# Two fixed experts at the head of the first expert stage, and five smaller rearrangements

### What does this kernel compute?

```python
hf = modulate(rms_norm(x, g_ffn), mod[:, 3], mod[:, 4])       # 512 x 1024
logits = hf @ w_router + b_router                             # 32 experts
top_val, top_idx = lax.top_k(logits, 4); gates = softmax(top_val)
u = xb @ w1[e] + b1[e]                                        # 1024 x 2048, for the tokens of e
act = glu * sigmoid(1.702 * glu) * (lin + 1)
y = act @ w2[e] + b2[e]                                       # 1024 x 1024
x = x + mod[:, 5] * sum_j(gates[j] * y_j)
...
xbc = silu(conv5(xbc))          # second block, 12 groups of 128 channels
x = layer_norm(alpha * x + gate * (mix @ w_out)) * g + b      # before the second mixture
```

### What was edited?

Experts 0 and 1 always come first, with 2 blocks each, so their identity is known before the router has run; 8 of their 12 chunks are requested during the router, 5 at the start of the turning stage and 3 in the choosing stage. In each later pair the light rank comes before the heavy one. The first router turns raw rows and applies the norm's rate to the logits; the stage that normed rows in front of it is gone, and normed rows are stored for the gather from the logits stage. The combining stage requests all 16 gathers at once and sums the bias and two of the four expert rows on TensorE. The layer norm takes its sums from the output projection's additions, gets its gain and bias loaded ahead, and squares, roots and scales tile by tile. GpSimd convolves all 12 groups.

```diff
-BY_RANK1 = [6] + [4] * 4 + [3] * 10 + [2] * 12 + [1] * 4 + [0]
+FIXED1 = 2
+BY_RANK1 = [2] * FIXED1 + [6] + [4] * 4 + [3] * 10 + [2] * 10 + [1] * 4 + [0]
+AHEAD1 = 8
...
+def in_turn(by_rank, fixed=0):
+    n = sum(x > 0 for x in by_rank) - fixed
+    ranks = [*range(fixed)] + [fixed + x for i in range((n + 1) // 2) for x in dict.fromkeys((n - 1 - i, i))] if fixed else \
+        [x for i in range((n + 1) // 2) for x in dict.fromkeys((i, n - 1 - i))]
...
-            for c in range((DS + SG * SN) // P):
+            for c in range(DXBC // P):
...
-                    if t == 2 and 1 <= head <= conv_ops:
-                        convolve(head - 1)
...
+def turn_raw(core, k, name, b, prefetch, x_rows):
...
+                    mm = pe.transpose(psum[:, m, t * P:(t + 1) * P], k.x[:, t, m * P:(m + 1) * P], k.ident[:])
...
+def logits_of_raw(core, k, name, b, r, width, loaded, xn, rows):
...
+                ins = engine.activation(xn[:, t], k.x[:, t], ACT.Copy, scale=b.rates[:, t:t + 1])
...
+            act.wait_ge(s.xn_made, TX)
+            store_rows(k, xn[:], rows)(act)
...
+                step.later(dve.scalar_tensor_tensor(out=r.logits[:, t], in0=psum[:, 1, t * 32:(t + 1) * 32],
+                                                    scalar=b.rates[:, t:t + 1], in1=c.offset[:], op0=ALU.mult, op1=ALU.add))
...
+def choose_first(core, k, r, oneh, mask, ring):
...
+            for j in range(AHEAD1 - 3, AHEAD1):
+                ring.load_ahead(sync, j)
...
+class FirstWeights:
...
+    def load_ahead(self, sync, j):
+        turn = j // self.PER
+        self.load(sync, j, self.of(slice(turn, turn + 1), j % self.PER)).then_inc(self.k.ahead_landed[turn], 16)
...
+            if turn * per + c < AHEAD1:
+                engine.wait_ge(k.ahead_landed[turn], weights.ahead_of(turn))
...
+                e = ranks[turn] if turn < FIXED1 else \
+                    sync.value_load(r.order[0:1, ranks[turn]:ranks[turn] + 1], min_val=0, max_val=E1 - 1)
...
+                    if j >= AHEAD1:
+                        weights.load(sync, j, weights.of(ds(e, 1), c)).then_inc(landed[turn % 2][c], 16)
...
+def combine(core, k, name, r, y_rows, rows, top, bias, x_rows):
...
+                    pool.indirect_dma_start(b.got[:, t, j], None, y_rows,
+                                            bass.IndirectOffsetOnAxis(ap=r.dest[:, i:i + 1], axis=0))\
+                        .then_inc(first[t] if j < by_tensor else rest[t], 16)
...
+                for j in range(by_tensor):
+                    for c in range(D // BANK):
+                        mm = pe.matmul(sums_ps[:, t, c * BANK:(c + 1) * BANK], b.shares[:, t, j],
+                                       b.got[:, t, j, c * BANK:(c + 1) * BANK], start=False, stop=j == by_tensor - 1)
...
+                def before(engine):
+                    load(engine)
+                    for j in range(AHEAD1 - 3):
+                        ring.load_ahead(engine, j)
...
+                act.activation(b.junk[:], k.x[:, t], ACT.Square, bias=b.means[:, t:t + 1],
+                               accum_out=b.squares[:, t:t + 1]).then_inc(s.squared, 1)
```

More of the change, by code:

```diff
@@ L456, in _ @@
             dve.wait_ge(s.vector_step, step.count)
[L459 to L482, removed]
 def to_features(core, k, name, groups, prefetch=None):
@@ L1708, in first_mixer, with project_out @@
         project_out(core, k, "out1", lambda t, i: m.mix[:, t, i * P:(i + 1) * P], MIX1, args.w_out[0], k.rows1, 1.0)
-def project_out(core, k, name, mix, width, w_out, rows, alpha, gain=None):
+def project_out(core, k, name, mix, width, w_out, rows, alpha, gain=None, norm=None):
     kc = width // P
@@ L1738, in add, with norm_rows_after, places_by_rank @@
             return dve.scalar_tensor_tensor(out=k.x[:, t, cols], in0=k.x[:, t, cols], scalar=alpha, in1=bank,
-                                            op0=ALU.mult, op1=ALU.add)
+                                            op0=ALU.mult, op1=ALU.add,
+                                            **({"accum_out": k.x_sums[:, n, t:t + 1]} if norm else {}))
+        def norm_rows_after(sync, i, slot):
+            if i == 0:
+                view = core.ring.slots[:, slot].rearrange("p k n -> p (k n)")
+                for j, row in enumerate(norm):
+                    sync.dma_start(view[:, j * D:(j + 1) * D], on_all(row)).then_inc(k.norm_loaded, 16)
         project_split(core, k, name, chunks, add, extra=("gate_loaded",), vector_only=True,
                 loads=lambda sync, s: sync.dma_start(b.gate[:], on_all(rows[0:1, 2 * D:3 * D]))
-                .then_inc(s.gate_loaded, 16))
-def places_by_rank(core, k, name, r, oneh, mask, layout, experts, top, static_rows, over, tiles):
+                .then_inc(s.gate_loaded, 16), after=norm_rows_after if norm else None)
+    return len(chunks) % SLOTS
+def places_by_rank(core, k, name, r, oneh, mask, layout, experts, top, static_rows, over, tiles, stored, fixed):
     nc, psum = core.nc, core.psum
@@ L1756, in places_by_rank @@
     E = experts
-    with buffers(core, pos=[P, TX, E], count=[E, 1], key=[E, 1], keys=[E, E], greater=[E, E], rank=[E, 1], has=[E, E],
+    with buffers(core, pos=[P, TX, E], first=[E, 1], count=[E, 1], key=[E, 1], keys=[E, E], greater=[E, E], rank=[E, 1], has=[E, E],
                  layout=[E, 2, E], picked=[E, 2, E], mine=[E, 2], rest=[E, 1], full=[E, L // RB], more=[E, 1], shift=[E, 1],
@@ L1889, in load_router, with _, keep @@
     return go
+def turn_raw(core, k, name, b, prefetch, x_rows):
+    psum = core.psum
+    by_scalar = (2, 5)
+    with buffers(core, junk=[P, D], sums=[P, TX], roots=[P, TX], warm=[P, 1]) as c, \
+            stage(core, name, "turned", "kept", "warmed", "squared", "rooted", "rated") as (block, s):
+        @block.sync
+        def _(sync):
+            prefetch(sync)
+        @block.tensor
+        def _(pe):
+            for m in range(DC):
+                for t in range(TX):
+                    mm = pe.transpose(psum[:, m, t * P:(t + 1) * P], k.x[:, t, m * P:(m + 1) * P], k.ident[:])
+                mm.then_inc(s.turned, 1)
+        def keep(engine, m):
+            engine.wait_ge(s.turned, m + 1)
+            scaled_copy(engine, b.turned[:, m, :], psum[:, m, :], m, lambda m: k.scale1f[:, m:m + 1], None).then_inc(s.kept, 1)
+        @block.scalar
+        def _(act):
+            act.dma_start(x_rows.rearrange("(t p) d -> p t d", p=P), k.x[:]).then_inc(k.x_stored, 16)
+            act.activation(c.warm[:], k.eps[:, 0:1], ACT.Sqrt).then_inc(s.warmed, 1)
+            for t in range(TX):
+                if t:
+                    act.wait_ge(s.squared, t)
+                act.activation(c.junk[:], k.x[:, t], ACT.Square, accum_out=c.sums[:, t:t + 1]).then_inc(s.squared, 1)
+                if t >= 2:
+                    keep(act, by_scalar[t - 2])
+            act.wait_ge(s.squared, TX)
+            act.activation(c.roots[:], c.sums[:], ACT.Sqrt, scale=1.0 / D, bias=k.eps[:, 0:1]).then_inc(s.rooted, 1)
+            act.wait_ge(s.warmed, 1)
+        @block.vector
+        def _(dve):
+            for m in range(DC):
+                if m not in by_scalar:
+                    keep(dve, m)
+            dve.wait_ge(s.rooted, 1)
+            dve.reciprocal(b.rates[:], c.roots[:]).then_inc(s.rated, 1)
+            dve.wait_ge(s.rated, 1)
+            dve.wait_ge(s.kept, DC)
@@ new lines, in logits_of_raw, with scaled_rows, _ @@
+def logits_of_raw(core, k, name, b, r, width, loaded, xn, rows):
+    psum, turned = core.psum, b.turned
+    groups = P // 32
+    by_scalar = TX // 2
+    with buffers(core, partial=[P, L], products=[P, DC, width], products_sum=[P, width], offset=[P, width]) as c, \
+            stage(core, name, "summed", "kept", "joined", "shift_summed", "offset_summed", "xn_made", "vector_step") as (block, s):
+        def scaled_rows(engine, t):
+            if engine.engine == mybir.EngineType.Activation:
+                ins = engine.activation(xn[:, t], k.x[:, t], ACT.Copy, scale=b.rates[:, t:t + 1])
+            else:
+                ins = engine.tensor_scalar(xn[:, t], k.x[:, t], b.rates[:, t:t + 1], None, ALU.mult)
+            ins.then_inc(s.xn_made, 1)
+        @block.tensor
+        def _(pe):
+            pe.wait_ge(k.router_loaded, loaded)
+            for kc in range(DC):
+                g = kc % groups
+                mm = pe.matmul(psum[g * 32:(g + 1) * 32, 0, :], b.w[:, kc, :], turned[:, kc, :], start=kc < groups,
+                               stop=kc >= DC - groups)
+            mm.then_inc(s.summed, 1)
+            pe.wait_ge(s.shift_summed, 1)
+            pe.matmul(psum[:, 2, 0:width], k.ones[:], c.products_sum[:], start=True, stop=True).then_inc(s.offset_summed, 1)
+            pe.wait_ge(s.kept, 1)
+            for t in range(TX):
+                mm = pe.matmul(psum[:, 1, t * 32:(t + 1) * 32], c.partial[:, t * P:(t + 1) * P], k.join[:], start=True,
+                               stop=True)
+            mm.then_inc(s.joined, 1)
+        @block.scalar
```

(131 more changed lines are left out.)

218 lines of the change are left out of this document (95 added, 123 removed).

### What does the profiler show before the change?

How to read it: one execution, slowest core, us unless ns; L and a number is a source line. 1 busy time by engine, 2 the same in 40 slices (tenths; PEclk the granted TensorE clock), 3 DMA queues, 4 the chain that set the end, 5 groups by cost and what they waited for, 6 DMA issues and landing times. The chain is left out here.

```text
span 2641.3 us, 43783 instructions
## 1 busy us (share of the span) xinstructions
PE 2162.1 (82%) x18060; PEld 1223.0 (46%) x18060; DVE 1044.6 (40%) x1992; ACT 736.8 (28%) x1868; POOL 255.9 (10%) x219
## 2 busy tenths in 40 slices
PE   3989779749998998888889886599979976693895
PEld 2965256633333343333333332488856634572442
DVE  2235455442222222222222222646167678434343
ACT  3223445221111110111111110244156658411222
POOL 0000000000000000000000001100089540000001
PEclk8999889959999899998998997799989995795897
DMA  6356710238999999999999996522000011301995
GB/s 221 112 197 235 283 55 1 74 143 337 421 421 420 415 420 421 421 422 422 421 421 421 421 421 251 169 80 96 1 1 1 1 65 64 136 5 59 417 418 201
DMA packets 147195, 628.03 MB, mean 238 GB/s; under 512 B 34420, under 2 KB 65396, under 8 KB 93240
## 3 DMA queue, kind: packets, MB, share of 16 engines
q1 hardware_dynamic: 118728, 579.76, 54.2%
q0 software_dynamic: 8064, 29.36, 2.9%
q10 hardware_dynamic: 20208, 16.15, 1.9%
HBM read 591.85 MB, written 33.38 MB: 237 GB/s over the span
## 5 line engine op out<-in xcount | busy, mean ns | idle before, releaser
L2156 PE MATMUL psum<-w,x 128*32 128x512 f32 x5184 | 622.0, 628 | 112.7 <-DMA w<-in_w_mlp 103.7
L2156 PEld LDWEIGHTS psum<-w,x 128*32 128x32 f32 x5184 | 163.7, 113 | 511.0 <-issue 340.2
L2316 DVE TENSOR_TENSOR u<-psum,x 128x512 f32<-128x512 f32 x81 | 56.0, 692 | 715.9 <-PE psum L2156 715.9
L739 PE MATMUL psum<-high 128*128 128x512 f32 (+3 forms) x832 | 293.0, 352 | 38.2 <-DVE low L761 38.2
L2165 PE MATMUL psum<-w,act_turned 128*32 128x256 f32 x5184 | 299.9, 384 | 4.3 <-DMA w<-in_w_mlp 4.0
L739 PE MATMUL psum<-high,low 128*128 128x512 f32 (+3 forms) x832 | 292.2, 351 | 0.0
L739 PE MATMUL psum<-low,high 128*128 128x512 f32 (+3 forms) x832 | 292.0, 351 | 0.0
L2165 PEld LDWEIGHTS psum<-w,act_turned 128*32 128x32 f32 x5184 | 168.9, 112 | 164.1 <-issue 66.3
L761 DVE TENSOR_TENSOR low<-weight_slots,high 128x1024 fp32r<-128x1024 f32 (+3 forms) x84 | 89.3, 1067 | 262.2 <-ACT high L755 261.7
L739 PEld LDWEIGHTS psum<-high 128*128 128x128 f32 x832 | 159.1, 191 | 60.8 <-ACT high L755 37.7
L2257 ACT ACTIVATE sig<-glu 128x256 f32<-128x256 f32 x81 | 34.5, 426 | 485.1 <-DVE glu L2317 485.0
(11 more groups left out here) (503 smaller groups left out, 2809.7 us busy)
## 6 DMA issues: line engine op xcount, KB each, us to landing
w<-in_w_mlp SPq DMA_DIRECT2D x192, 2048.0 KB, 28.4
weight_slots<-in_w_ada SPq DMA_DIRECT2D x12, 2048.0 KB, 11.0
weight_slots<-in_w_mod SPq DMA_DIRECT2D x12, 2048.0 KB, 10.9
weight_slots<-in_w_in SPq DMA_DIRECT2D x9, 2048.0 KB, 8.9
gu<-in_w_gate SPq DMA_DIRECT2D x16, 1024.0 KB, 29.3
gu<-in_w_up SPq DMA_DIRECT2D x16, 1024.0 KB, 31.4
down<-in_w_down SPq DMA_DIRECT2D x16, 1024.0 KB, 30.6
weight_slots<-in_w_out SPq DMA_DIRECT2D x6, 2048.0 KB, 11.4
```

Source lines behind the costliest of these rows:

```text
L739: mm = pe.matmul(psum[:, p.group % 8, 0:p.width], *p.operands(x, weights[:, n % 2], u * QK_ + kc, kc), start=p.first and u == 0 and kc == ...
L2156: mm = pe.matmul(psum[g * RB:(g + 1) * RB, bank, :], b.turned[:, kc, q * RB:(q + 1) * RB], w[:, i, g * BANK:(g + 1) * BANK], start=kc == 0 ...
L2316: step.reach(dve.tensor_tensor(b.u[:], psum[:, bank, :], b.bias[:], ALU.add), s.biased, at + 1)
```

### What were the times without the change?

| What | us |
|---|---|
| median of 3 runs | 2644.3 |
| the profiled execution, its own time | 2643.12 |
| its span in the trace | 2641.3 |
| TensorE matmul busy | 2162.1 (82%) |
| VectorE busy | 1044.6 (40%) |
| ScalarE busy | 736.8 (28%) |
| GpSimd busy | 255.9 (10%) |
| mean granted TensorE clock, share of full speed | 0.891 |

### What was expected?

The first expert stage was taken as bound by its weight stream, then, with 8 chunks prefetched, by TensorE's own work plus residual waits. Savings of 55 + 7 + 8 + 2 = 72 us gave 2572 us, between 2540 and 2608.

### Did it help?

Run time went down by 1.6%.

The changed kernel takes 2607.1 us (median of 4 runs, 2602.4 to 2608.5) against 2646.1 us before (median of 4 runs): a ratio of 0.984, 95% interval 0.982 to 0.986, or 39 us less. It is faster beyond the noise, by 1.6%, about half of what was forecast. The two profiled executions have spans of 2606.6 and 2641.3 us, so the traces hold 34.7 us of the difference. In the fences on timelines the columns are start and length in us, engine, line, operation, and in brackets the idle time before and what ended it.

A forecast was written before the change was run, and what follows sets the result against it.

The forecast's parts named there:

- 10 us from the rest: Layer norm and combining stage after the first expert stage: 8 us and 2 us saved, the convolution counted at nothing.
- the 7 us for the router: First router: dropping the norm before the transposes removes most of TensorE's 12 us idle; 7 us, with prefetch competing against row stores.
- The 55 us for the experts' waits: First expert stage: of TensorE's 108 us of waiting for weights, about 55 us go.
- a floor: First expert stage: with 184 chunks needing 917 us, TensorE's 922 us of products plus some residual waits set the end.
- its 40 us: First router: 8 chunks, 40 us of weight stream, move into the router's idle 54 us.
- The light-first order: First expert stage: keeps part of the saved waiting by leaving less of the ring stalled; no separate size.
- The small terms: Behind the first expert stage: combining stage 2 us, layer norm 8 us, convolution nothing.
- The combining stage: Combining stage: sixteen more products on TensorE cost about what removed VectorE sums and earlier gathers give back; 2 us saved.
- The convolution: Second block: the convolution moves under attention, and nothing was counted for it.
- The layer norm: Layer norm: loses four of eight passes of a bit over 1 us and overlaps its tail; about 8 us saved.
- The way to the other side: First expert stage: experts 0 and 1 above 64 tokens add three blocks of 30 us, about 2662 us; slower given 0.06.

### Why was the prediction right about the direction and the range, and wrong about where the gain lies?

The forecast was 2572 us, 72 us less, with 62 us from the first router and expert stage and 10 us from the rest; 2607 us were measured, 39 us less, 1 us inside the upper end of its range. Two errors went opposite ways. Router and expert stage gave almost nothing, and the rest gave about 35 us. That the total lies in the range is luck: with the 10 us forecast for the rest it would have been some 2632 us. The chance of 0.91 went to "faster"; the gain is clear of the noise, but at 1.6% it is small, and whoever calls everything within 2% the same has the outcome that was given 0.03.

Of the forecast's two terms for router and experts, the 7 us for the router became a loss of 21: the stage behind it made its first request at 600.9 us instead of 580.0. The 55 us for the experts' waits became 22: from that request to the last product the stage took 1018.8 us instead of 1040.4. Two causes share what is missing: a wait that the prefetch makes, worth some 20 us by experiment, and waits for weights that stayed, of which 21 us went and not 55 even with that wait removed.

**What the new router and expert stage gained was lost in a wait that the prefetch itself makes. This is the main cause of the measured outcome, in which the smaller rearrangements bring nearly all of the 39 us.** The eight chunks, 16 MB, go into the same SyncE queue as the router's small loads. The 8 KB table that the placement of tokens needs lands 31.5 us after its request instead of about 2, and VectorE stands still for 25.7 us. The expert stage begins some 21 us later, and what the early weights win is spent. With the table requested first the kernel took 2586 us instead of 2607; with no prefetch at all it took 2615 us. So the wait costs some 20 us, and without it the prefetch is worth 28. The forecast had the prefetch compete only with the stores of rows. The two stores of 2 MB, which went through ScalarE's queue, landed in 8.7 and 20.4 us; the second took 6.6 us without the prefetch, but even so it had landed some 20 us before the table. The Trainium skill, "DMA: Bandwidth & Descriptors", section "Queues, rings and completion order", says that a DMA engine takes the descriptors of one ring in order and goes round between the queues that have work; the trace agrees: the table, requested at 552.1 us behind the chunks, landed at about 584 us, as their stream ran dry, while a store requested on the other queue at 543 us landed at about 564, in the middle of that stream.

**Taking the norm away was worth what was said, and lost at once.** The transposes start 10 us sooner. But the logits then wait for the router's bias of 16 KB, which takes 12.8 us to land (3.4 before), and TensorE idles 8 us for it. Only about 3 us of the ten reach the logits. This load is requested ahead of the chunks, in the same queue: without the prefetch, with a 2 MB store beside it on ScalarE's queue, it took 8.5 us and the logits came 6 us sooner; with the table first it still took 12.1. Standing ahead of the chunks was enough for the table (2.2 us) but not for the bias, and why is not shown.

**TensorE's work was taken for a floor that it is not.** The forecast held that once 40 us of the stream are moved ahead, 184 chunks (917 us) fall under TensorE's 922 us of busy time, and TensorE sets the end. With the table first and half of each chunk loaded from the twelfth on, the same products took 876 us from first to last, at a granted clock of 1.00 from 660 to 1000 us; with the whole chunks they took 1006. The 922 us were measured at a granted clock of 0.95 in that stretch, in a stage that stops for weights again and again; part of that busy time was itself a consequence of waiting. So the stream goes on setting the pace, at 414 GB/s from 1000 to 1580 us with the table first, for most of the stage.

**So the prefetch gives less than its 40 us even without the wait.** With the table first, TensorE waits 87 us for weights, against 108 before: 21 us went, where the forecast had 55 go, so this term falls short by more than the table's wait costs. The trace suggests two reasons, which no run took apart. The stream's lead is not kept: while the six blocks of the heaviest expert are worked off the ring is full, SyncE once waits 42.9 us for a free slot, and the queues fall to 312 GB/s between 700 and 740 us (20 GB/s from 700 to 710). And the stage ends with two experts of three blocks each, and TensorE works for 90 us after its last wait for weights (1503 to 1594 us). The light-first order, counted as a help, is not shown to be one: with the heavy rank first again, and the table first, the kernel took 2594 us against 2586, and the intervals overlap.

**The small terms were sized too low.** The combining stage was counted at 2 us and gave 9: sixteen added products on TensorE were to cost about what they save, beside a row in which eight products took 14 us at a slow clock, but four of them take 3.7 us once they follow each other, at a granted clock of 0.77 over the stage instead of 0.52. They run beside VectorE, whose instructions there span 21.7 us after 32.5 before. The convolution was counted at nothing because it lies under the attention; yet the attention depended on VectorE: with its ten instructions put back the stretch took 199 us, without them 191. The layer norm was counted at 8 us and gave 9. The second router, whose weights are no longer requested behind a 2 MB store, was not counted and gave 5. These three figures, 9, 9 and 5, are read from the two traces; of the small terms only the convolution's was tested by itself. With the old router and expert stage put back beside all of these, the kernel took 0.986 of the time before, against 0.984 for the whole change: about 36 of the 39 us.

**The way to the other side did not come up.** Experts 0 and 1 with more than 64 tokens each could have added blocks to the loop; it ran once, as before (81 blocks in both traces).

### What carries over to other kernels?

A prefetch into an idle stretch is not free for the small loads in its queue. Before adding one, list every small load that will be requested after it on the same queue and move those ahead of it (here some 20 us); another engine's queue was not tried. Then look at the loads ahead of it as well: the router's bias was one, and landed late all the same. And take an engine's floor from stretches in which it does not wait: in this stage full of waits its busy time was too high (922 us, against 876 from first to last without waits), with the granted clock at 0.95 instead of 1.00.

### What was not expected of the hardware?

An 8 KB load needed 31.5 us behind 2 MB loads of its own queue, 2.0 us without them and 2.2 us ahead of them. TensorE's product of 512 columns for an expert took 628 ns on the mean in a stage with waits and 595 to 597 ns without them (granted clock 0.95 and 1.00 from 660 to 1000 us). GpSimd's twelve groups of the convolution, 183 us, ran beside the attention, which took 191 us with them and 199 with two of them on VectorE. Identical code between attention and layer norm took 251.1 us in one execution and 255.7 in another. The granted clock differs with it: from 120 to 150 us into that stretch it was 0.66 in the first and 0.52 in the second; what sets this off is open.
